# Prompt attention: value products of two heads side by side, values stationary, probabilities normalised before they are turned

## The edit

Both heads of a pair now keep all their turned probabilities in SBUF (`pT[0]` and `pT[1]`, 36 blocks of 128 columns each). The value products of a pair's query block are issued for both heads together, once the second head has come to that block: the 64 value columns are stationary and 128 probability columns move, head 0 writes PSUM partitions 0 to 63 and head 1 partitions 64 to 127. The result has the turned form already, so that `turn_att` falls away. As rows of queries now lie along the free axis, the division by the row sum is done on VectorE on the whole row of probabilities before they are turned (`normalise`). The turning and the copies move one step later, the value products four to twelve steps later. To make room, buffers are laid out anew, and the loads of head data, of values and the first loads of sample attention are reordered.

```diff
@@ -1536,21 +1534,29 @@
             eng.wait_ge(sem(f"tok_stored{t}"), 16 * (8 * N_IT + 1))
         eng.wait_ge(sem("states_stored"), 64)
         eng.wait_ge(sem("past_stored"), 32)
-        v_rows = o["v_prompt"][0, 0].rearrange("(m p) h d -> p m (h d)", p=128)
-
         def body(i, last):
+            eng.wait_ge(sem("pa_max"), i * 16 + 8)
+            bias_load(eng, i, 0)
+            eng.wait_ge(sem("pa_split"), i * 2 + 2)
+            head_loads(eng, i, 1)
+            eng.wait_ge(sem("pa_max"), i * 16 + 16)
+            bias_load(eng, i, 1)
+            eng.wait_ge(sem("pa_pv"), i * 8 + 8)
             for hh in range(2):
-                hd = i * 2 + hh
-                eng.wait_ge(sem("pa_max"), i * 16 + 8 * hh + 8)
-                eng.dma_start(kbias[hh][:], bias_dram[ds(hd, 1), :].to_broadcast([128, TP])).then_inc(sem(f"kbias_loaded{hh}"), 16)
-                eng.wait_ge(sem("pa_pv"), i * 16 + 8 * hh + 8)
-                eng.dma_start(vh[hh][:], v_rows[:, :, ds(hd * 64, 64)]).then_inc(sem(f"vh_loaded{hh}"), 16)
-                if not (last and hh == 1):
-                    eng.wait_ge(sem("pa_split"), hd + 2)
-                    head_loads(eng, i, hh + 1)
+                value_load(eng, i, hh)
+            if not last:
+                eng.wait_ge(sem("pa_split"), i * 2 + 3)
+                head_loads(eng, i, 2)
         with eng.Fori(0, PAIRS - 1) as i:
             body(i, False)
         body(PAIRS - 1, True)
+
+    def bias_load(eng, i, hh):
+        eng.dma_start(kbias[hh][:], bias_dram[ds(i * 2 + hh, 1), :].to_broadcast([128, TP])).then_inc(sem(f"kbias_loaded{hh}"), 16)
+
+    def value_load(eng, i, hh):
+        v_rows = o["v_prompt"][0, 0].rearrange("(m p) h d -> p m (h d)", p=128)
+        eng.dma_start(vh[hh][:], v_rows[:, :, ds((i * 2 + hh) * 64, 64)]).then_inc(sem(f"vh_loaded{hh}"), 16)
 
     def head_loads(eng, i, ahead):
 
...
@@ -1583,7 +1589,7 @@
 
         def turn(i, k):
             hh, qi = k // 8, k % 8
-            eng.wait_ge(sem("pa_exp"), i * 16 + k + 1)
+            eng.wait_ge(sem("pa_prob"), i * 16 + k + 1)
             eng.wait_ge(sem("pa_c4"), i * 16 + k + 1)
             for kb in range(qi + 1):
                 if kb == 4:
...
@@ -1595,27 +1601,21 @@
             if qi >= 4:
                 last.then_inc(sem("pa_t5"), 1)
 
-        def values(i, k):
-            hh, qi = k // 8, k % 8
+        def values(i, qi):
+
             if qi == 0:
-                eng.wait_ge(sem(f"vh_loaded{hh}"), i * 16 + 16)
-            eng.wait_ge(sem("pa_out"), i * 16 + k + 1)
-            if k <= 1:
-                eng.wait_ge(sem("pa_turned_in"), i * 8 + 7 + k)
-            elif k >= 10:
-                eng.wait_ge(sem("pa_turned_in"), i * 8 + k - 1)
-            eng.wait_ge(sem("pa_c4"), i * 16 + k + 2)
+                for hh in range(2):
+                    eng.wait_ge(sem(f"vh_loaded{hh}"), i * 16 + 16)
+            eng.wait_ge(sem("pa_turned_in"), i * 8 + qi + 7)
+            eng.wait_ge(sem("pa_c4"), i * 16 + 8 + qi + 2)
+            if qi >= 4:
+                eng.wait_ge(sem("pa_c5"), i * 8 + qi + 2)
             for kb in range(qi + 1):
-                if kb == 4:
-                    eng.wait_ge(sem("pa_c5"), i * 8 + 4 * hh + qi - 4 + 2)
-                last = eng.matmul(ps[6 + k % 2][:, 0:HD], pT[k % 2][:, 128 * kb:128 * kb + 128], vh[hh][:, kb, :],
-                                  start=(kb == 0), stop=(kb == qi))
+                for hh in range(2):
+                    at = turned_row(qi) + 128 * kb
+                    last = eng.matmul(ps[6 + qi % 2][64 * hh:64 * hh + 64, 0:128], vh[hh][:, kb, :], pT[hh][:, at:at + 128],
+                                      start=(kb == 0), stop=(kb == qi), skip_group_check=True)
             last.then_inc(sem("pa_pv"), 1)
-
-        def turn_att(i, m):
-
-            eng.wait_ge(sem("pa_out"), i * 16 + 8 + m + 1 + 2)
-            eng.transpose(ps[6 + m % 2][:, 128:256], att[:, m, :], ident).then_inc(sem("pa_at"), 1)
 
         def body(i, first=False, last=False):
             for k in range(STEPS):
...
@@ -1623,15 +1623,14 @@
                     scores(i, k + 2)
                 elif not last:
                     scores(i + 1, k + 2 - STEPS)
-                turn(i, k)
                 if k >= 1:
-                    values(i, k - 1)
-                if k >= 10:
-                    turn_att(i, k - 10)
-                if k == 0 and not first:
-                    turn_att(i - 1, 7)
-            values(i, STEPS - 1)
-            turn_att(i, 6)
+                    turn(i, k - 1)
+                elif not first:
+                    turn(i - 1, STEPS - 1)
+                if k >= 12:
+                    values(i, k - 12)
+                elif k < 4 and not first:
+                    values(i - 1, k + 4)
 
         scores(0, 0)
         scores(0, 1)
...
@@ -1639,7 +1638,13 @@
         with eng.Fori(1, PAIRS - 1) as i:
             body(i)
         body(PAIRS - 1, last=True)
-        turn_att(PAIRS - 1, 7)
+        turn(PAIRS - 1, STEPS - 1)
+        for qi in range(4, 8):
+            values(PAIRS - 1, qi)
+
+    def turned_row(qi):
+
+        return 128 * (qi * (qi + 1) // 2)
 
     def split_head_hi(eng, i, hd, hh):
 
...
@@ -1657,6 +1662,14 @@
                 eng.wait_ge(sem("pa_neg"), i * 16 + k + 1)
                 eng.activation(pr[k % 4][:, 0:keys], pr[k % 4][:, 0:keys], ACT.Exp, bias=stat[:, k % 4, 1:2],
                                accum_out=stat[:, k % 4, 2:3]).then_inc(sem("pa_exp"), 1)
+
+            def copy_low(i, k):
+                hh, qi = k // 8, k % 8
+                cols = 128 * min(4, qi + 1)
+                eng.wait_ge(sem("pa_t4"), i * 16 + k + 1)
+                eng.wait_ge(sem("pa_pv"), i * 8 + qi + 1)
+                eng.activation(pT[hh][:, turned_row(qi):turned_row(qi) + cols], ps[4][:, 0:cols],
+                               ACT.Copy).then_inc(sem("pa_c4"), 1)
 
             if first:
                 exp(i, 0)
...
@@ -1665,14 +1678,16 @@
                     exp(i, k + 1)
                 elif not last:
                     exp(i + 1, 0)
-                cols = 128 * min(4, k % 8 + 1)
-                eng.wait_ge(sem("pa_t4"), i * 16 + k + 1)
-                eng.wait_ge(sem("pa_pv"), i * 16 + k - 1 + 16)
-                eng.activation(pT[k % 2][:, 0:cols], ps[4][:, 0:cols], ACT.Copy).then_inc(sem("pa_c4"), 1)
+                if k >= 1:
+                    copy_low(i, k - 1)
+                elif not first:
+                    copy_low(i - 1, STEPS - 1)
                 if k == 1:
                     split_head_hi(eng, i, i * 2 + 1, 1)
                 if k == 9 and not last:
                     split_head_hi(eng, i, i * 2 + 2, 0)
+            if last:
+                copy_low(i, STEPS - 1)
         body(0, first=True)
         with eng.Fori(1, PAIRS - 1) as i:
             body(i)
...
@@ -1711,46 +1726,47 @@
             eng.wait_ge(sem("pa_max"), i * 16 + k + 1 + 16)
             eng.tensor_scalar(st_[:, 1:2], st_[:, 0:1], -1.0, None, ALU.mult).then_inc(sem("pa_neg"), 1)
 
-        def output(i, k):
-            hh, qi = k // 8, k % 8
+        def normalise(i, k):
+            keys = 128 * (k % 8 + 1)
             st_ = stat[:, k % 4, :]
             eng.wait_ge(sem("pa_exp"), i * 16 + k + 1)
             eng.reciprocal(st_[:, 3:4], st_[:, 2:3]).then_inc(sem("pa_rec"), 1)
             eng.wait_ge(sem("pa_rec"), i * 16 + k + 1)
-            eng.wait_ge(sem("pa_pv"), i * 16 + k + 1 + 16)
-            eng.tensor_scalar(att[:, qi, HD * hh:HD * hh + HD], ps[6 + k % 2][:, 0:HD], st_[:, 3:4], None,
-                              ALU.mult).then_inc(sem("pa_out"), 1)
+            eng.tensor_scalar(pr[k % 4][:, 0:keys], pr[k % 4][:, 0:keys], st_[:, 3:4], None,
+                              ALU.mult).then_inc(sem("pa_prob"), 1)
+
+        def copy_high(i, k):
+            hh, qi = k // 8, k % 8
+            cols, at = 128 * (qi - 3), turned_row(qi) + 512
+            eng.wait_ge(sem("pa_t5"), i * 8 + 4 * hh + qi - 4 + 1)
+            eng.wait_ge(sem("pa_pv"), i * 8 + qi + 1)
+            eng.tensor_copy(pT[hh][:, at:at + cols], ps[5][:, 0:cols]).then_inc(sem("pa_c5"), 1)
 
         def split_att(i, m):
 
-            src = ps[6 + m % 2][:, 128:256]
+            src = ps[6 + m % 2][:, 0:128]
             hi = acts_hi[:, ds(i, 1), 128 * m:128 * m + 128].rearrange("p o t -> p (o t)")
             lo = acts_lo[:, ds(i, 1), 128 * m:128 * m + 128].rearrange("p o t -> p (o t)")
-            eng.wait_ge(sem("pa_at"), i * 8 + m + 1)
+            eng.wait_ge(sem("pa_pv"), i * 8 + m + 1 + 8)
             eng.tensor_scalar(hi, src, 1.0, None, ALU.mult).then_inc(sem("att_hi"), 1)
             eng.wait_ge(sem("att_hi"), i * 8 + m + 1)
             eng.tensor_tensor(lo, src, hi.bitcast(F32), ALU.subtract).then_inc(sem("pa_turned_in"), 1)
 
         def body(i, first=False, last=False):
             for k in range(STEPS):
-                hh, qi = k // 8, k % 8
+                normalise(i, k)
```

(47 more changed lines are left out.)

## The program it belongs to

```python
def fox_prompt(q, k, v, logf):
    s_len = q.shape[1]
    ft = jnp.swapaxes(jnp.cumsum(logf, axis=1), 1, 2)
    scale = HEAD_DIM ** -0.5
    outs = []
    for blk in range(s_len // Q_BLOCK):
        q0, q1 = blk * Q_BLOCK, (blk + 1) * Q_BLOCK
        s = jnp.einsum('bqhd,bkhd->bhqk', q[:, q0:q1], k[:, :q1]).astype(jnp.float32) * scale
        s = s + ft[:, :, q0:q1, None] - ft[:, :, None, :q1]
        mask = jnp.arange(q1)[None, :] <= jnp.arange(q0, q1)[:, None]
        p = jax.nn.softmax(jnp.where(mask, s, -jnp.inf), axis=-1)
        outs.append(jnp.einsum('bhqk,bkhd->bqhd', p.astype(v.dtype), v[:, :q1]))
    return jnp.concatenate(outs, axis=1)
```

## Where the time went without the edit

| | |
|---|---|
| median of 3 runs | 3579.31 us (3576.27 to 3580.65) |
| the profiled execution | 3583.42 us, span 3581.6 us |
| busy over the whole span | PE 95%, DVE 36%, ACT 25%, POOL 20% |
| prompt attention, from 1880 to 2215 us of the span | 335.00 us |
| in it PE / DVE / ACT / POOL busy | 306.83 / 224.06 / 195.58 / 72.40 us |
| granted clock of TensorE in it, by slices of 40 to 50 us | 0.84 to 1.00 |

### Its profile

How to read it: one execution, slowest core, us unless ns; L and a number is a source line. 1 busy time by engine, 2 the same in 40 slices (tenths; PEclk the granted TensorE clock), 3 DMA queues, 4 the chain that set the end, 5 groups by cost and what they waited for, 6 DMA issues and landing times.

```text
span 3581.6 us, 55984 instructions
## 1 busy us (share of the span) xinstructions
PE 3391.1 (95%) x22063; PEld 3240.7 (90%) x22063; DVE 1279.7 (36%) x2835; ACT 912.3 (25%) x1363; POOL 715.6 (20%) x333
## 2 busy tenths in 40 slices
PE   7999999999999999999998998778999999999997
PEld 5999999999889999999988887557998999999996
DVE  5322222232464141414116675332415322233225
ACT  4111111111233241423305664222113111111112
POOL 1222222222112111112212221000122222232220
PEclk8999999999999999999999998988999999999998
DMA  5322222221113122222534345897211111111101
GB/s 209 95 94 89 87 94 82 94 82 51 62 46 104 67 92 85 74 92 73 176 128 105 85 99 150 288 306 281 92 48 36 35 59 35 35 47 35 59 12 53
DMA packets 249158, 343.29 MB, mean 96 GB/s; under 512 B 39261, under 2 KB 186133, under 8 KB 248786
## 3 DMA queue, kind: packets, MB, share of 16 engines
q1 hardware_dynamic: 222610, 308.41, 27.1%
q10 hardware_dynamic: 26432, 33.18, 2.5%
HBM read 293.54 MB, written 48.01 MB: 95 GB/s over the span
## 4 chain that ended last, share of the span: by engine, by line
PE 88%; DVE 4%; DMA 3%; issue 2%; ACT 2%; SPq 1%; DVEq 0%; ACTq 0%
PE psum L285 25%; PE psum L289 25%; PE psum L288 25%; PE psum L1611 3%; DMA kc<-in_cache_k 2%; PE psum L1591 2%; PE psum L1825 1%; PE psum L474 1%; PE psum L704 1%; PE psum L1168 1%; DVE h_f L721 1%; PE psum L1873 1%; PE psum L1578 1%; SPq L1787 1%; PE psum L1579 1%
## 5 line engine op out<-in xcount | busy, mean ns | idle before, releaser
L285 PE MATMUL psum<-acts_hi,w_hi 128*128 128x384 f32 x4032 | 1373.7, 341 | 31.0 <-issue 18.6
L289 PE MATMUL psum<-acts_hi,w_lo 128*128 128x384 f32 x4032 | 1357.4, 337 | 0.0
L288 PE MATMUL psum<-acts_lo,w_hi 128*128 128x384 f32 x4032 | 1355.4, 336 | 0.0
L285 PEld LDWEIGHTS psum<-acts_hi,w_hi 128*128 128x128 f32 x4032 | 761.5, 189 | 51.9 <-issue 29.5
L275 POOL TENSOR_TENSOR w_lo<-w_raw,w_hi 128x2048 fp32r<-128x2048 f32 x106 | 492.1, 4653 | 1372.8 <-ACT w_hi L269 1372.8
L288 PEld LDWEIGHTS psum<-acts_lo,w_hi 128*128 128x128 f32 x4032 | 761.4, 189 | 3.4
L289 PEld LDWEIGHTS psum<-acts_hi,w_lo 128*128 128x128 f32 x4032 | 760.9, 189 | 0.0
L967 DVE TENSOR_TENSOR u_f<-psum,gated 128x384 f32<-128x384 f32 x132 | 73.6, 557 | 1020.4 <-ACT gated L920 1020.4
L1007 DVE SCALAR_TENSOR_TENSOR x<-psum,mods,x 128x384 f32<-128x384 f32 (+1 forms) x552 | 314.7, 570 | 195.1 <-PE psum L289 195.1
L269 ACT ACTIVATE w_hi<-w_raw 128x2048 fp32r<-128x2048 f32 x106 | 200.5, 1909 | 628.9 <-PE psum L285 598.3
L285 PE MATMUL psum<-u_hi,w_hi 128*128 128x384 f32 x1056 | 356.4, 338 | 0.0
(11 more groups left out here) (235 smaller groups left out, 2830.2 us busy)
## 6 DMA issues: line engine op xcount, KB each, us to landing
w_raw<-in_ffn_w SPq DMA_DIRECT2D x66, 1024.0 KB, 5.4
kc<-in_cache_k SPq DMA_DIRECT2D x16, 2048.0 KB, 13.7
vc<-in_cache_v SPq DMA_DIRECT2D x16, 2048.0 KB, 9.9
w_raw<-in_w_ada SPq DMA_DIRECT2D x28, 1024.0 KB, 5.0
w_raw<-in_w_in SPq DMA_DIRECT2D x28, 1024.0 KB, 5.3
sp<-sample_bias SPq DMA_DIRECT2D x128, 65.0 KB, 4.9
ada_w<-in_w_ada SPq DMA_DIRECT2D x4, 2048.0 KB, 15.4
w_raw<-in_w_ada_f SPq DMA_DIRECT2D x8, 1024.0 KB, 5.5
```

Of the source, the lines that this page charges most:

```text
L285: pass1 = eng.matmul(out, whi, ahi, start=first, stop=False)
L288: eng.matmul(out, whi, alo, start=False, stop=False)
L289: return eng.matmul(out, wlo, ahi, start=False, stop=last)
```

## On the chip

Change in run time: -0.45%.

After the change the kernel takes 3563.24 us (median of 6 runs, 3562.37 to 3567.24) against 3579.98 us before (6 runs on the same chip): a ratio of 0.9955, 95% interval 0.9944 to 0.9967, so 16.7 us faster. The forecast was 3545 us with a range of 3513 to 3588 us: the direction and the range hold, the gain is just under half of the 35 us that were forecast.

A forecast was written before the change was run, and what follows sets the result against it. TensorE was taken to set the pace in prompt attention: 62 and 7 us off it, VectorE rising to about 246 us, half the gain lost to waits, so 35 us off 3579 us. Predicted 3545 us, range 3513 to 3588 us.

The forecast's parts named there:

- the sum: The prediction's tally for prompt attention: 62 and 7 us off TensorE, divisions about 58 us on VectorE, 35 us off 3579 us.
- TensorE sets the pace before: In prompt attention TensorE, busy 306.83 of 335 us against VectorE's 224.06, holds nearly all its work on the path.
- Two heads side by side need 0.055 us a record, 62 us less in all: Value products in prompt attention: 1,152 records fall from about 124 us to 62 us as column groups run side by side.
- set-up matmuls of another shape: Matmuls writing four groups of 32 partitions, 512 columns in 0.12 us a record, from which running side by side was inferred.
- the 64 turns of the output: TensorE's turns of the output in prompt attention, which go away: another 7 us less.
- The divisions cost about 58 us: 128 VectorE divisions grow from 36.3 us to about 58 us, at 812 ns for 1,024 columns; VectorE about 246 us busy.
- TensorE and VectorE come close, half of TensorE's gain is lost to waits, and the stage loses 35 us: Prompt attention: TensorE needs about 265 us, VectorE near 280 with gaps; the stage takes about 300 us, not 265.
- The share of one half: Prompt attention: half of TensorE's gain lost to waits, as both engines are close and their heavy steps do not coincide.
- The way to the other side, TensorE at half clock through pauses: Rival in prompt attention: VectorE makes TensorE pause in every pair, half clock mostly, about 3600 us; slower had chance 0.21.

## Afterwards

### Why the prediction was half right

**The main cause of the measured outcome.** A record of TensorE's value products became as short as forecast, but the divisions of whole probability rows on VectorE cost 93.6 us instead of the 58 us of the sum. Most of the surplus comes from divisions that stand still while GpSimd subtracts (the low parts of keys and queries, 2.4 us each). With only those subtractions cut to 32 columns from the second pair of heads on, the kernel took 3546.1 us instead of 3563.2, prompt attention 300.7 us instead of 320.5, and the divisions 68.8 us. The same cut in the kernel before changed nothing (3580.7 against 3580.3 us). So without most of the stretching the kernel gets back 16 to 17 of the 18 us by which it missed the forecast of 3545 us.

**TensorE sets the pace before: right.** It had 306.0 us of work in 342.0. Its value products lie on the path after the change as well: with only their order changed, TensorE got 39.2 us more work and the kernel 35.6 us longer.

**Two heads side by side need 0.055 us a record, 62 us less in all: right for the record, too much for TensorE's work.** The figure was read from set-up matmuls of another shape. After the change a block of 28 records took 1.75 us and one of 32 took 1.97 us, so 0.055 us each and 63 us for 1,152. The gain depends on the two heads taking turns in the queue: with all blocks of one head before those of the other, a record took 0.11 us and the kernel 3598.8 us, slower than before the change. But TensorE's busy time fell by 48.5 us, not by the 69 that the sum took off with the 64 turns of the output. Counted from each record's start to the next one's, or to its own end before a pause, value products and turns of the output lost 61 us and the scores 3 us, while the turns of probabilities and the products with the mask took 16 us more. TensorE now waits 44.2 us before the turns where it waited 16.0, and before each pause the last record counts with its full length of 0.28 us.

**The divisions cost about 58 us: the step that failed, in its size.** They took 93.6 us. The forecast scaled one row, 812 ns for 1,024 columns, by the number of columns. Two things were missed. A small one: a short division has a fixed part (287 ns for 128 columns, where the scaling gives 101), worth some 8 of the 10.8 us between 58 and the 68.8 us measured without the later subtractions; the other 2 us are the first pair, whose subtractions were left whole. The large one is 24.8 us, from 68.8 to 93.6: a division of 384 columns took 2.49 us where it began just after a subtraction of GpSimd and 0.42 us elsewhere. The price was taken from a row of another stage, without asking what GpSimd does beside the new divisions. VectorE's busy time in the stage came to 276.4 us, where 246 were forecast.

**TensorE and VectorE come close, half of TensorE's gain is lost to waits, and the stage loses 35 us: not borne out, and near the mark without the subtractions partly by luck.** With the subtractions cut the kernel gained 32.7 us on the kernel before, close to the 35 of the forecast, and both engines had 252 us of work. But that sum comes out by two errors that cancel: TensorE got rid of 53.7 us there, not 69, and 32.7 us (by the kernel's time) to 41.3 (by the traced stage, 342.0 to 300.7) of them came through, not half. The share of one half was not worked out from any row. In the real kernel 21.5 of 48.5 us came through.

**Outside the stage the forecast saw nothing.** In the traces the span lost 1.8 us of the stage's gain again, with 2.0 us more of waiting for the second block of cached keys. It was not tested apart, and executions of one kernel differ by more (3574.7 to 3583.5 us before the change).

**The way to the other side, TensorE at half clock through pauses: did not happen.** Single stretches at the lower level are there (seven turns in 1.73 us after a pause of 0.78, where 0.95 us is usual; the granted clock was 0.50 from 2053 to 2055 us), but over the stage it was 0.95 against 0.92 before.

**What stays open.** With both the subtractions and the divisions cut to 32 columns the kernel took 3530.6 us and the stage 288.6 us with 248 us of TensorE's work. The rest is mostly waits for ScalarE's copy out of the one PSUM bank of turned blocks (23.8 us) and for the first bias rows (10 us). Which of them could be had was not tried. One head after the other cost 39.3 us with short divisions and 35.6 us with full ones, and cutting the subtractions won 17.2 us from VectorE: each engine holds part of the steps, and which steps are whose was not mapped.

### What to carry to other kernels

When a change moves work to VectorE, look at what GpSimd does at the same time before a duration is taken from a row. In this kernel a pass from SBUF to SBUF waited for GpSimd's instruction beside it, however few its columns (32 columns: 0.24 us alone, up to 1.57), while the pass that takes the row maxima, which reads PSUM, kept its length (0.81 us beside it, 0.82 alone). When work is taken from the busiest engine, add up the next one too: here the second engine went from 224 to 276 us, and of the 48.5 us that TensorE got rid of 21.5 came through. Products with 64 stationary columns are worth issuing in turns for the two halves of the output, since the order alone was worth 35.6 us.

### What the runs showed of the hardware

- A division cut to 32 columns took 240 ns alone and up to 1,566 ns beside a subtraction of GpSimd. Its end followed the end of the subtraction by 0.04 us; at full width the stretched divisions ended 0.21 to 0.35 us after it. A division of 384 columns that started 0.21 us before a subtraction kept its 0.42 us.
- GpSimd's own subtractions hardly changed (keys 2,364 ns in the mean before, 2,381 after, queries 2,378 and 2,427): VectorE paid nearly all.
- The float32 products with 64 stationary and 128 moving columns took 0.11 us a record one after the other on the same half and 0.055 us in turns, with nothing else changed. In turns, a record of the second half started 0.01 us after one of the first. In blocks of at most 8 records the order made no difference (0.66 and 0.67 us for 8).
